# Four of six MLP down products computed by seven block products instead of eight

## The chip, the cores and the metric

One core of one Trainium2 chip. The metric is device time in microseconds (us) of one execution of the kernel; several executions are shown and their median is used.

## The reference, cut to what matters

Two layers on 512 tokens of width 1024, all in float32. The change touches the last product of each layer's gated MLP:

```
u = xn @ w_up                                   # (512, 1024) @ (1024, 5632)
u = causal depthwise convolution of width 3, plus bias
gate, up = split(u)                             # 2816 columns each
h = h + (silu(gate) * up) @ w_down              # (512, 2816) @ (2816, 1024)
```

Around it stand an attention mixer (layer 0) or a pooling mixer (layer 1) and a gated embedding; a final norm ends the kernel. These are as they were.

## The kernel before

Activations lie transposed: features on the 128 partitions, the 512 tokens as columns. TensorE multiplies at reduced precision, so `exact` (L1298) makes each product from three matmuls: every operand is split into a high part (a copy by ScalarE into the reduced format) and a low part (VectorE subtracts the high part from the original), and high x high, high x low and low x high are added up in PSUM.

Weights come as 191 units of 128 x 1024 numbers. SP loads a unit into one of 4 raw slots once VectorE has split the unit 4 places earlier (`load`, L340). ScalarE makes `w_hi` (`split_hi`, L385), VectorE `w_lo` (`split_lo`, L827), TensorE runs the unit's 24 matmuls of 512 columns and counts `unit_done`; VectorE then reads the PSUM bank and counts `evac_done`. Splits run two units ahead (LOOK = 2) in the written order of each engine; there are 4 slots and 4 banks, and an engine that waits holds up all that is behind it in its own order.

The 22 tiles of the MLP are done in three parts (8, 8 and 6 tiles). The up phase of a part has two units a tile (gate and up), four a pass of a loop (`up_body`: L635 for ScalarE, L1155 for VectorE, L1642 for TensorE; the last pass is written out). For each unit VectorE does u = bank x inv (L1162), a `w_lo`, and two convolution taps (L1167, L1172); ScalarE does a `w_hi`, the first tap (L643) and, after the first of the two units, silu (L648). After the second unit VectorE multiplies g = silu x up (L1178), ScalarE copies `g_hi` (L650), VectorE makes `g_lo` (L1180). In the down phase (L1662) each of 8 units is one tile of 128 output features: k = 8 tiles of g, three matmuls each, then VectorE adds the bank into the residual h (L1067).

## Time and profile before

| what | value |
|---|---|
| median of 3 runs | 1097.99 us (1097.59 to 1098.13) |
| the profiled execution | 1097.67 us |
| its span, first to last instruction | 1095.8 us |
| TensorE busy, matmuls | 1087.7 us, 5148 |
| VectorE busy | 717.8 us (66%) |
| ScalarE busy | 515.8 us (47%) |
| mean granted TensorE clock | 0.998 |

The span is what the profile divides by; the execution's own time has about 2 us more around it. PE is TensorE, PEld its weight loads, DVE VectorE, ACT ScalarE, POOL GpSimd. The duration of a matmul in the profile contains its way through the array, so neighbours overlap: the pace is the distance between two starts. "Idle before" names the engine whose signal ended the wait.

### The profile page before, as it was taken

How to read it: one execution, taken by the hardware profiler on the slowest of the kernel's cores; microseconds unless marked ns; L12 is line 12 of the kernel's file. 1: busy time of each engine (PE TensorE's matmuls, PEld its weight loads, DVE VectorE, ACT ScalarE, POOL GpSimd, SP SyncE). 2: the span in 40 equal slices, each digit the busy share in tenths (PEclk: the TensorE clock that was granted, in tenths of full speed). 3: DMA queues.
4: the chain of work that ended last, by engine and by line, in shares of the span. 5: the costliest groups of instructions: out<-in, count | busy, mean ns of one | idle time of the engine just before them, and what ended most of it. 6: DMA issues, size and time to landing. Idle time of an engine off the chain costs nothing.

```text
span 1095.8 us, 14440 instructions
## 1 busy us (share of the span) xinstructions
PE 1087.7 (99%) x5148; PEld 907.7 (83%) x5148; DVE 717.8 (66%) x1103; ACT 515.8 (47%) x777; POOL 27.8 (3%) x86
## 2 busy tenths in 40 slices
PE   9999999999999999999999999999999999999997
PEld 8888888888888888888888889888888888888886
DVE  7567878656774377744777878777437773477636
ACT  6456667554543144421445667444314442244554
POOL 0001101020000000000000000000000000000001
PEclk9999999999999999999999999999999999999999
DMA  9214133332323233332333221332323334233411
GB/s 331 63 58 92 54 96 72 104 102 90 96 96 115 78 96 96 98 117 78 93 108 123 97 92 58 96 99 95 118 80 101 92 105 117 77 95 97 135 59 77
DMA packets 31408, 108.14 MB, mean 99 GB/s; under 512 B 3649, under 2 KB 3649, under 8 KB 31361
## 3 DMA queue, kind: packets, MB, share of 16 engines
q1 hardware_dynamic: 30288, 105.13, 31.1%
q0 software_dynamic: 784, 1.85, 0.6%
q8 instruction: 30, 0.49, 0.2%
q10 hardware_dynamic: 288, 0.53, 0.1%
q14 instruction: 18, 0.14, 0.0%
HBM read 105.39 MB, written 2.11 MB: 98 GB/s over the span
## 4 chain that ended last, share of the span: by engine, by line
PE 99%; DMA 0%; ACT 0%; DVE 0%; issue 0%; DVEq 0%; ACTq 0%
PE bank L1303 31%; PE bank L1305 31%; PE bank L1304 31%; PE bank L1419 2%; PE bank L1323 1%; PE bank L1432 1%; PE bank L1617 0%; DMA gain_and_h<-in_gain_and_x 0%; PE bank L1701 0%; PE bank L1614 0%; PE bank L1357 0%; PE bank L1354 0%; PE bank L1360 0%; PE bank L1339 0%; PE bank L1329 0%; PE bank L1342 0%
## 5 line engine op out<-in xcount | busy, mean ns | idle before, releaser
L1303 PE MATMUL bank<-x_hi,w_hi 128*128 128x512 f32 x896 | 350.2, 391 | 0.0
L1305 PE MATMUL bank<-x_hi,w_lo 128*128 128x512 f32 x896 | 348.8, 389 | 0.0
L1304 PE MATMUL bank<-x_lo,w_hi 128*128 128x512 f32 x896 | 348.7, 389 | 0.0
L833 DVE TENSOR_TENSOR w_lo<-w_raw,w_hi 128x1024 fp32r<-128x1024 f32 (+1 forms) x189 | 226.0, 1197 | 44.5 <-ACT w_hi L393 44.4
L393 ACT ACTIVATE w_hi<-w_raw 128x1024 fp32r<-128x1024 f32 (+1 forms) x189 | 193.8, 1030 | 109.5 <-PE bank L1305 109.5
L1305 PEld LDWEIGHTS bank<-x_hi,w_lo 128*128 128x128 f32 x896 | 168.2, 188 | 35.2
L1303 PEld LDWEIGHTS bank<-x_hi,w_hi 128*128 128x128 f32 x896 | 168.2, 188 | 34.7 <-issue 0.4
L1304 PEld LDWEIGHTS bank<-x_lo,w_hi 128*128 128x128 f32 x896 | 168.3, 188 | 34.5
L1303 PE MATMUL bank<-g_hi,w_hi 128*128 128x512 f32 x352 | 136.9, 389 | 0.0
L1304 PE MATMUL bank<-g_lo,w_hi 128*128 128x512 f32 x352 | 136.9, 389 | 0.0
L1305 PE MATMUL bank<-g_hi,w_lo 128*128 128x512 f32 x352 | 136.9, 389 | 0.0
L643 ACT ACTIVATE c<-u,params 128x512 f32<-128x512 f32 x88 | 71.9, 817 | 106.7 <-DVE u L1162 106.7
L1162 DVE TENSOR_TENSOR u<-bank,inv 128x512 f32<-128x512 f32 x88 | 60.7, 690 | 92.5 <-PE bank L1305 92.4
L1067 DVE TENSOR_TENSOR gain_and_h<-bank,gain_and_h 128x512 f32<-128x512 f32 x56 | 38.6, 689 | 104.3 <-PE bank L1305 104.3
L650 ACT ACTIVATE g_hi<-g 128x512 f32 (+1 forms) x44 | 27.8, 632 | 118.8 <-DVE g L1178 118.8
L1304 PEld LDWEIGHTS bank<-g_lo,w_hi 128*128 128x128 f32 x352 | 66.1, 188 | 13.8
L1305 PEld LDWEIGHTS bank<-g_hi,w_lo 128*128 128x128 f32 x352 | 66.1, 188 | 13.7
L1303 PEld LDWEIGHTS bank<-g_hi,w_hi 128*128 128x128 f32 x352 | 66.1, 188 | 13.7
L1172 DVE SCALAR_TENSOR_TENSOR c<-u,params,c 128x512 f32<-128x512 f32 x88 | 66.1, 752 | 10.3 <-DVE c L1167 1.7
L1167 DVE SCALAR_TENSOR_TENSOR c<-u,params,c 128x512 f32<-128x512 f32 x88 | 66.1, 751 | 2.3 <-ACT c L643 0.9
L648 ACT ACTIVATE s<-c 128x512 f32<-128x512 f32 x44 | 27.8, 632 | 75.2 <-DVE c L1172 75.2
L1180 DVE TENSOR_TENSOR g_lo<-g,g_hi 128x512 f32 (+1 forms) x44 | 30.5, 693 | 38.1 <-ACT g_hi L650 38.1
(237 smaller groups left out, 1169.3 us busy)
## 6 DMA issues: line engine op xcount, KB each, us to landing
w_raw<-in_weights SPq DMA_DIRECT2D x189, 512.0 KB, 3.5
gain_and_h<-in_xT SPq DMA_DIRECT2D x7, 256.0 KB, 5.6
o_inv<-o_rows POOLq DMA_DIRECT2D x7, 256.0 KB, 4.5
out<-emb SPq DMA_DIRECT2D x3, 512.0 KB, 3.0
p_raw<-in_pT SPq DMA_DIRECT2D x1, 1024.0 KB, 10.2
w_raw<-in_weights SPq DMA_DIRECT2D x2, 256.0 KB, 3.7
gain_b<-in_final_gain SPq DMA_DIRECT2D x1, 512.0 KB, 4.2
gain_and_h<-in_gain_and_x ACTq DMA_DIRECT2D x1, 260.0 KB, 3.7
```

The lines of the kernel that those rows point to most:

```text
L393: act.activation(w_hi[s][:, 0:w], w_raw[s][:, 0:w], ACT.Copy).then_inc(hi_done, 1)
L643: act.activation(c32[:, c, :], u32[:, c, PAD:PAD + SEQ], ACT.Identity, scale=tap(layer, 2, j + c * FT), bias=conv_bias(layer, j + c * FT)) ...
L648: act.activation(s32[:, :], c32[:, 0, :], ACT.Silu).then_inc(silu_done, 1)
L833: dve.tensor_tensor(w_lo[s][:, 0:w], w_raw[s][:, 0:w], w_hi[s][:, 0:w].bitcast(F32), ALU.subtract).then_inc(lo_done, 1)
L1067: dve.tensor_tensor(h[:, m, :], src, h[:, m, :], ALU.add).then_inc(evac_done, 1)
L1162: dve.tensor_tensor(u32[:, c, PAD:], bank[2 * v + c][:, :], inv[:, :], ALU.mult).then_inc(evac_done, 1)
L1167: dve.scalar_tensor_tensor(out=c32[:, c, :], in0=u32[:, c, PAD - 1:PAD - 1 + SEQ], scalar=tap(layer, 1, j + c * FT), in1=c32[:, c, :], op0 ...
L1172: dve.scalar_tensor_tensor(out=c32[:, c, :], in0=u32[:, c, PAD - 2:PAD - 2 + SEQ], scalar=tap(layer, 0, j + c * FT), in1=c32[:, c, :], op0 ...
L1180: dve.tensor_tensor(g_lo[:, 2 * a + v, :], g32[:, :], g_hi[:, 2 * a + v, :].bitcast(F32), ALU.subtract).then_inc(glo_done, 1)
L1303: pe.matmul(dst, w1, m1, start=start and i == 0, stop=False)
L1304: pe.matmul(dst, w1, m0, start=False, stop=False)
L1305: last = pe.matmul(dst, w0, m1, start=False, stop=stop and i == len(parts) - 1)
```

## The change

For parts 0 and 1 of both layers the product of w_down and g is taken as 2 x 2 blocks. Output rows are cut into two quads of 4 tiles; within a quad, output tiles and the part's 8 k-tiles are sorted by parity into blocks A11, A12, A21, A22 of the weights, and g into even and odd tiles of the first and second 256 tokens. Seven products stand for the usual eight, with fifteen additions of blocks: four sums of weights (S1 = A21 + A22, S2 = S1 - A11, S3 = A11 - A21, S4 = A12 - S2), four differences of shares of g (T1 to T4), and seven additions out of PSUM. Each step is 2 output tiles x 4 k-tiles x 3 = 24 matmuls of 256 columns; a quad has 7 steps, a part 14. Steps take the place of units in the order of splits (4 slots as before), but only 8 raw units are loaded for the 14.

- VectorE makes the sums of weights inside `seven_lo` (a split of a step) and `first_sum`, `fourth_sum`; ScalarE's `seven_hi` waits for them. `seven_read` adds a bank into two tiles of h, 256 tokens each; of a quad's three banks (X, Z, Y) X collects four steps and Z two, so a later step waits for the read of an earlier one.
- In the up phases of these parts `seven_shares` replaces g and g_lo. Even tile: two products of 256 columns (one half of the tokens each), the difference T1 (256), and 512 columns to split. Odd tile: a product of 512, a pair of differences (T3 and T2, 512), the difference T4 (256), and 1280 columns to split. Parts 0 and 1 look three units ahead, not two.
- SP's loop is written out, the separate first pass of the first up phase of layer 1 goes, the band constants of GpSimd are made in the last part of layer 0, the final gain is loaded in the last part of layer 1, and some buffers share memory in other ways.

The diff, cut to its core:

```diff
+STEPS = ("A11", "S1", "S2", "A12", "S3", "S4", "A22")
+RAWS = ("A11", "A12", "A21", "A22")
+FREED_BY = {"A11": 4, "A12": 6, "A21": 5, "A22": 7}
...
+            if part in SEVEN_PARTS:
+                add(f"down{layer}{part}", QUADS * len(STEPS), KT, QUADS * len(STEPS), QUADS * len(RAWS))
...
+        READS = (("X", 0, 0), ("Z", 1, 1), ("X", 0, 1), ("Y", 0, 0), ("X", 1, 1), ("Z", 0, 1), ("X", 1, 0))
+        SHARE = {"A11": B11, "S1": T1, "S2": T2, "A12": B21, "S3": T3, "S4": B22, "A22": T4}
+        INTO = {"A11": "X", "S1": "Z", "S2": "X", "A12": "Y", "S3": "X", "S4": "Z", "A22": "X"}
+        BANK_OF = ({"X": 4, "Z": 5, "Y": 6}, {"X": 7, "Z": 4, "Y": 5})
...
+            return LOOK + 1 if part in SEVEN_PARTS else LOOK
...
+                sp.wait_ge(lo_done, raw_freed(r - SLOTS))
+                load(r).then_inc(raw_in[raw_slot(r)], 16)
...
+                elif step == "S1":
+                    act.wait_ge(s1_done, nth)
+                    src = w_sum
...
+                act.wait_ge(unit_done, n - SLOTS + 1)
+                act.activation(w_hi[slot_of(n)][:, :], src[:, :], ACT.Copy).then_inc(hi_done, 1)
...
-                    body(0, split_ahead=True)
-                with act.Fori(alone, bodies - 1) as a:
+                with act.Fori(0, bodies - 1) as a:
...
+                n = PHASES[name][0] + u + look_of(int(name[-1]))
...
+                                if part in SEVEN_PARTS and v and c and isinstance(a, int) and a == tiles // 2 - 1:
+                                    split_hi(PHASES[f"down{layer}{part}"][0] + 3)
...
+                                act.wait_ge(t_done, 2 * a + v + nth_seven_tile(layer, part) + 1)
+                                to, src = (slice(B21 * HALF, SHARES * HALF), gt[:, 3 * HALF:]) if v else (
+                                    slice(0, B21 * HALF), gt[:, HALF:3 * HALF])
+                                act.activation(gs_hi[:, a, to], src, ACT.Copy).then_inc(ghi_done, 1)
...
+            def first_sum(name, quad):
+                for block in ("A21", "A22"):
+                    r = quad_raw(name, quad, block)
+                    dve.wait_ge(raw_in[raw_slot(r)], landed(r))
+                a21, a22 = (w_raw[raw_slot(quad_raw(name, quad, b))][:, :] for b in ("A21", "A22"))
+                n = PHASES[name][0] + len(STEPS) * quad
+                if quad:
+                    dve.wait_ge(lo_done, n - 1)
+                dve.tensor_tensor(w_sum[:, :], a21, a22, ALU.add).then_inc(s1_done, 1)
...
+                dve.wait_ge(hi_done, n + 1)
+                dve.tensor_tensor(w_lo[slot_of(n)][:, :], src, w_hi[slot_of(n)][:, :].bitcast(F32),
+                                  ALU.subtract).then_inc(lo_done, 1)
+                if step == "A11" and quad == 0:
+                    first_sum(name, quad)
+                if step == "S1":
+                    dve.wait_ge(lo_done, n + 1)
+                    dve.tensor_tensor(w_sum[:, :], w_sum[:, :], a11, ALU.subtract).then_inc(s2_done, 1)
+                if step == ("S2" if quad else "S1"):
+                    dve.wait_ge(s1_done, nth)
+                    dve.tensor_tensor(a21, a11, a21, ALU.subtract).then_inc(s3_done, 1)
+                if step == "A12" and quad:
+                    fourth_sum(name, quad)
+            def fourth_sum(name, quad):
+                dve.wait_ge(s2_done, combos_before(name, quad) + 1)
+                dve.wait_ge(lo_done, PHASES[name][0] + len(STEPS) * quad + STEPS.index("S2") + 1)
+                a12 = w_raw[raw_slot(quad_raw(name, quad, "A12"))]
+                dve.tensor_tensor(w_sum[:, :], a12[:, :], w_sum[:, :], ALU.subtract).then_inc(s4_done, 1)
+            def seven_read(name, k):
+                n = PHASES[name][0]
+                quad, at = divmod(k, len(READS))
+                b, row, tokens = READS[at]
+                first = GROUP * quad + row
+                dve.wait_ge(unit_done, n + k + 1)
+                if at:
+                    dve.wait_ge(evac_done, result_of(name, k - 1))
...
+                dst = h[:, first:first + 3:2, tokens * HALF:(tokens + 1) * HALF]
+                dve.tensor_tensor(dst, bank[BANK_OF[quad][b]][:, :].rearrange("p (m c) -> p m c", m=2), dst,
+                                  ALU.add).then_inc(evac_done, 1)
...
+                        if ends:
+                            seven_read(down, 0)
+                        dve.wait_ge(silu_done, pair + 1)
+                        dve.wait_ge(conv_done, 2 * pair + 2)
+                        if v == 0:
+                            dve.tensor_tensor(gt[:, 0:HALF], s32[:, HALF:], c32[:, 1, HALF:], ALU.mult).then_inc(gmul_half, 1)
+                            dve.tensor_tensor(gt[:, HALF:SEQ], s32[:, 0:HALF], c32[:, 1, 0:HALF], ALU.mult).then_inc(gmul_done, 1)
+                            dve.wait_ge(gmul_half, nth + 1)
+                            dve.wait_ge(gmul_done, pair + 1)
+                            dve.tensor_tensor(gt[:, SEQ:3 * HALF], gt[:, 0:HALF], gt[:, HALF:SEQ], ALU.subtract).then_inc(t_done, 1)
+                            src, to = gt[:, HALF:3 * HALF], slice(0, B21 * HALF)
+                        else:
+                            dve.tensor_tensor(gt[:, 3 * HALF:5 * HALF], s32[:, :], c32[:, 1, :], ALU.mult).then_inc(gmul_done, 1)
+                            dve.wait_ge(gmul_done, pair + 1)
+                            dve.tensor_tensor(gt[:, 5 * HALF:7 * HALF].rearrange("p (x c) -> p x c", x=2),
+                                              gt[:, 4 * HALF:5 * HALF].rearrange("p (o c) -> p o c", o=1).broadcast_to((P, 2, HALF)),
+                                              gt[:, 0:4 * HALF].rearrange("p (x c) -> p x c", x=2)[:, :, 0:HALF],
+                                              ALU.subtract).then_inc(pair_t, 1)
+                            dve.wait_ge(pair_t, nth + 1)
+                            dve.tensor_tensor(gt[:, 7 * HALF:], gt[:, 3 * HALF:4 * HALF], gt[:, 6 * HALF:7 * HALF],
+                                              ALU.subtract).then_inc(t_done, 1)
+                            src, to = gt[:, 3 * HALF:], slice(B21 * HALF, SHARES * HALF)
+                        if ends:
+                            split_lo(PHASES[down][0] + 3)
+                        dve.wait_ge(ghi_done, pair + 1)
+                        dve.tensor_tensor(gs_lo[:, a, to], src, gs_hi[:, a, to].bitcast(F32), ALU.subtract).then_inc(glo_done, 1)
                     loop(name, up_body)
+                    if part in SEVEN_PARTS:
+                        down = f"down{layer}{part}"
+                        n, steps = PHASES[down][0], QUADS * len(STEPS)
+                        seven_read(down, 1)
+                        split_lo(n + 4)
+                        seven_read(down, 2)
+                        fourth_sum(down, 0)
+                        seven_read(down, 3)
+                        split_lo(n + 5)
+                        for k in range(6, steps + look_of(part + 1)):
+                            split_lo(n + k)
+                            if k - 2 < steps:
+                                seven_read(down, k - 2)
+                            if k == len(STEPS):
+                                first_sum(down, 1)
...
+                    if opens:
+                        pe.wait_ge(lo_done, n + 1)
+                        read_before = {"S2": 1, "S3": 3, "S4": 2, "A22": 5}.get(step)
+                        if read_before:
+                            pe.wait_ge(evac_done, result_of(name, len(READS) * quad + read_before - 1))
+                        elif quad:
+                            pe.wait_ge(evac_done, result_of(name, {"A11": 0, "S1": 6, "A12": 5}[step]))
+                    for m in range(2):
+                        for j in ks:
+                            if quad == 0 and m == 0:
+                                pe.wait_ge(glo_done, pairs + 2 * j + odd + 1)
+                            cols = slice((GROUP * m + j) * P, (GROUP * m + j + 1) * P)
+                            out = dst[:, m * HALF:(m + 1) * HALF]
+                            begins = step in ("A11", "S1", "A12") and m == 0 and j == 0
+                            pe.matmul(out, w1[:, cols], gs_hi[:, j, at_share], start=begins, stop=False, skip_group_check=True)
+                            pe.matmul(out, w1[:, cols], gs_lo[:, j, at_share], start=False, stop=False, skip_group_check=True)
+                            last = pe.matmul(out, w0[:, cols], gs_hi[:, j, at_share], start=False,
+                                             stop=closes and m == 1 and j == ks[-1], skip_group_check=True)
+                    if closes:
+                        last.then_inc(unit_done, 1)
+                early, late = pair_range[:-1], pair_range[-1:]
+                product(0, 0, pair_range, True, True)
+                product(0, 1, pair_range, True, True)
+                product(0, 2, early, True, False)
+                product(0, 3, early, True, False)
+                product(0, 2, late, False, True)
+                product(0, 3, late, False, True)
+                for at in range(4, len(STEPS)):
+                    product(0, at, pair_range, True, True)
+                for at in range(len(STEPS)):
+                    product(1, at, pair_range, True, True)
```

## Rows read from the trace of the kernel before

**Rows 1.** The page: span, busy time by engine, chain that ended last

```profile
span 1095.8 us, 14440 instructions
...
PE 1087.7 (99%) x5148; PEld 907.7 (83%) x5148; DVE 717.8 (66%) x1103; ACT 515.8 (47%) x777; POOL 27.8 (3%) x86
...
PE 99%; DMA 0%; ACT 0%; DVE 0%; issue 0%; DVEq 0%; ACTq 0%
```

**Rows 2.** Timeline of TensorE: first matmul of a down phase, and the first behind it

```profile
331.33 0.39 PE L1303 MATMUL bank<-g_hi,w_hi 128*128 128x512 f32 x1
...
374.85 0.39 PE L1303 MATMUL bank<-x_hi,w_hi 128*128 128x512 f32 x1
```

**Rows 3.** Busy us (and instructions) by engine in an up and a down phase

```profile
core 0: us, PE busy (x) PEld busy (x) DVE busy (x) ACT busy (x) POOL busy (x), PEclk, DMA share, GB/s
...
379.00:466.00 87.00, 87.00 (x386) 72.03 (x385) 62.57 (x79) 36.79 (x46) 0.00 (x0) 1.00 0.31 93
466.00:510.00 44.00, 44.00 (x196) 36.44 (x195) 15.46 (x18) 9.86 (x10) 0.00 (x0) 1.00 0.34 105
```

**Rows 4.** Timeline of TensorE: first and last of 48 pool products of 256 columns

```profile
656.05 0.28 PE L1303 MATMUL bank<-w_hi,g_hi 128*128 128x256 f32 x1
...
661.67 0.28 PE L1305 MATMUL bank<-w_hi,g_lo 128*128 128x256 f32 x1
```

**Rows 5.** Timeline of VectorE: start, duration, operation, idle before, in an up loop

```profile
255.37 0.69 DVE L1162 TENSOR_TENSOR u<-bank,inv 128x512 f32<-128x512 f32 x1 [1.88 <-PE bank L1305]
255.98 1.22 DVE L833 TENSOR_TENSOR w_lo<-w_raw,w_hi 128x1024 fp32r<-128x1024 f32 x1
257.20 0.75 DVE L1167 SCALAR_TENSOR_TENSOR c<-u,params,c 128x512 f32<-128x512 f32 x1
258.10 0.75 DVE L1172 SCALAR_TENSOR_TENSOR c<-u,params,c 128x512 f32<-128x512 f32 x1
258.96 0.69 DVE L1178 TENSOR_TENSOR g<-s,c 128x512 f32<-128x512 f32 x1
260.57 0.69 DVE L1180 TENSOR_TENSOR g_lo<-g,g_hi 128x512 f32 x1 [0.92 <-ACT g_hi L650]
261.18 0.69 DVE L1162 TENSOR_TENSOR u<-bank,inv 128x512 f32<-128x512 f32 x1
```

**Rows 6.** Groups of VectorE by shape: busy us, mean ns, idle before

```profile
L833 DVE TENSOR_TENSOR w_lo<-w_raw,w_hi 128x1024 fp32r<-128x1024 f32 x173 | 210.7, 1219 | 33.5 <-ACT w_hi L393 33.5
...
L1067 DVE TENSOR_TENSOR gain_and_h<-bank,gain_and_h 128x512 f32<-128x512 f32 x56 | 38.6, 689 | 104.3 <-PE bank L1305 104.3
L1178 DVE TENSOR_TENSOR g<-s,c 128x512 f32<-128x512 f32 x44 | 30.5, 692 | 4.6
```

**Rows 7.** The chain in order of time: an addition of 256 columns (piece 8)

```profile
1090.16 0.44 DVE h_tok L1242
```

**Rows 8.** Groups of ScalarE by shape

```profile
L393 ACT ACTIVATE w_hi<-w_raw 128x1024 fp32r<-128x1024 f32 x173 | 180.5, 1049 | 109.5 <-PE bank L1305 109.5
...
L650 ACT ACTIVATE g_hi<-g 128x512 f32 x30 | 19.0, 632 | 82.7 <-DVE g L1178 82.7
```

**Rows 9.** Timeline of ScalarE: silu and the w_hi behind it

```profile
276.51 0.63 ACT L648 ACTIVATE s<-c 128x512 f32<-128x512 f32 x1 [0.84 <-DVE c L1172]
277.04 1.04 ACT L393 ACTIVATE w_hi<-w_raw 128x1024 fp32r<-128x1024 f32 x1
```

**Rows 10.** Timeline of VectorE in the same stretch

```profile
277.13 0.69 DVE L1162 TENSOR_TENSOR u<-bank,inv 128x512 f32<-128x512 f32 x1 [0.66 <-PE bank L1305]
278.12 1.23 DVE L833 TENSOR_TENSOR w_lo<-w_raw,w_hi 128x1024 fp32r<-128x1024 f32 x1 [0.30 <-ACT w_hi L393]
```

**Rows 11.** DMA issues: count, KB each, median us from issue to landing

```profile
w_raw<-in_weights SPq DMA_DIRECT2D x189, 512.0 KB, 3.5
```

**Rows 12.** Timeline of TensorE: its last matmul

```profile
1088.88 0.28 PE L1305 MATMUL bank<-w_hi,x_lo 128*128 128x256 f32 x1
```

**Rows 13.** Busy us by engine and granted clock (PEclk) behind the last matmul

```profile
1090.50:1091.00 0.50, 0.00 (x0) 0.00 (x0) 0.35 (x2) 0.49 (x2) 0.00 (x0) 1.00 1.04 406
1091.00:1091.50 0.50, 0.00 (x0) 0.00 (x0) 0.23 (x2) 0.42 (x2) 0.00 (x0) 0.53 1.03 401
1091.50:1092.00 0.50, 0.00 (x0) 0.00 (x0) 0.38 (x2) 0.21 (x2) 0.00 (x0) 0.50 0.28 103
```

226 lines of the change are left out of this document (160 added, 66 removed).

## The prediction

> **What bounds the kernel now.** I read the page's busy table first: TensorE is busy for 1087.7 of 1095.8 us, and the chain that ended last is TensorE for 99% of the span [rows 1]. So whatever the change takes out of TensorE's stream shortens the run, and whatever makes TensorE wait lengthens it by the whole wait. The timeline of TensorE gives its pace: a down phase of a part with 8 tiles runs from 331.33 to 374.85, 43.52 us for 8 x 8 x 3 = 192 matmuls of 512 columns, 0.2267 us each [rows 2]; the "mean ns of one" in the groups (389) contains the pipeline and is no pace. Then I asked how loaded the helpers are beside it: VectorE is busy 62.6 of 87 us in an up phase and 15.5 of 44 us in a down phase [rows 3]. The change spends just this room, so VectorE's order decides.
>
> **TensorE's own part.** Removed: 192 matmuls of 512 columns, 43.5 us a part. Added: 7 steps x 2 quads x 24 = 336 matmuls of 256 columns. The pool products already run such matmuls, each with weights of its own: 48 of them start between 656.05 and 661.67, 47 gaps of 0.1196 us [rows 4]. 336 x 0.1196 = 40.2 us. That is 3.3 us less a part, 13.4 us for the four. The Trainium skill ("TensorE: Matmul & The Clock Gate", Back-to-back issue gap) gives columns / 2.4 GHz plus 2.5 ns, 109 ns for 256 columns; by it the gain would be 14 us larger, but the trace has 119.6 ns, and I take the trace.
>
> **VectorE in the up phases.** One chain there (one unit) is u, w_lo and two convolution taps: 255.37 to 258.96, 3.6 us with the loop's register waits, 3.4 by the sum of the four durations where the pass is written out. Then g, ScalarE's g_hi and g_lo: 258.96 to 261.18, 2.2 us, 0.92 of it the wait for ScalarE's 0.63 with its two hand-overs [rows 5]. seven_shares replaces these 2.2 us. Durations by size: 512 columns 0.69, 1024 1.22 [rows 6], 256 0.44 [rows 7]; 1280 by the same step 1.48. ScalarE takes 0.63 for 512 and 1.05 for 1024 [rows 8], so 1.26 for 1280. Even tile: two products of 256 (0.9 with the wait behind them), T1 0.44, ScalarE 512 with hand-overs 0.92, gs_lo of 512 0.6: 2.9 us. Odd tile: product 0.8, pair of differences 0.8, T4 0.44, ScalarE 1280 with hand-overs 1.55, gs_lo of 1280 1.4: 5.0 us. One wait more: ScalarE makes w_hi of the second unit only after silu, which waits for the first unit's taps. As long as VectorE is ahead of TensorE this is hidden; when it is late it costs 0.9 us: in a pass of layer 0 that ScalarE held up, the taps ended at 276.5, ScalarE's w_hi began at 277.04 [rows 9], and VectorE's w_lo waited until 278.12, although u had begun at 277.13 only because TensorE was 0.66 late [rows 10].
>
> A late pass of two tiles is therefore 4 x 3.6 + 2 x 0.9 + 2.9 + 5.0 = 24.1 us on VectorE against 4 x 5.44 = 21.8 on TensorE. The first pass starts in step: its second chain waits for TensorE until 5.4 and ends with the shares at 5.4 + 3.6 + 2.9 = 11.9, 1.0 late; the fourth starts with its unit at 16.3 and ends at 25.0, 3.3 late. Then 2.3 more a pass: 5.6, 7.9. The cover is the third unit of lookahead: the fourth pass's first chain makes w_lo of the part's last unit 1.85 us after it starts, and TensorE wants that 10.9 us after the unit that released the chain. So 9 us are hidden, and the up phase itself costs TensorE nothing; at over 9 each further us would be paid in full.
>
> **The joint with the down phase.** Take T = 0 where TensorE could begin the down phase; the fourth pass then begins at -16.3 + 7.9 = -8.4. VectorE's order (operations as above, w_hi on ScalarE between them): first chain until -5.0; u, w_lo of A11 held by its w_hi (ends -2.2), sum S1, taps until 0.3; shares of the even tile, ending 3.3. Third chain: u, w_lo of S1 (5.0), sums S2 and S3 (7.4), taps until 8.9. Last chain: u, w_lo of S2 after its late w_hi (11.8), taps until 13.2; read 0 (13.9); product and T's until 15.6; w_lo of A12 (16.8); gs_lo (18.7). TensorE: A11 needs the even tile's gs_lo at its fourth pair, 2.3 us of waiting, ends 5.2; S1 ends 8.0; S2 adds into A11's bank and so waits for read 0, 5.9 us; A12 waits 0.8 for its w_lo; both end at 20.5, where four steps alone take 11.5. Behind it the order is tight: S3 waits for read 2 (0.6), S4 for its sum, w_hi and w_lo (0.6), S1 of the second quad for read 6, behind which stands a sum whose raw A22 is only released by w_lo of the first A22 and takes 3.5 us to land [rows 11] (1.6), S2 for read 7 (0.6). Sum of waits 12.4; 40.2 + 12.4 = 52.6 us instead of 43.5.
>
> **The clock.** Waits of 2 to 6 us are new for TensorE. In this trace the last matmul starts at 1088.88 [rows 12] and the granted clock is 1.00 until 1091.0, then 0.50 [rows 13], half speed, 1.2 in place of 2.4 GHz. Nothing here shows a fall inside the run. Bounds: nothing, if the waits are too short, up to a doubling of the whole joint. After the wait for read 0, S2's 18 early matmuls at half speed cost 2.2 us more, of which A12's wait already hides 0.8, and some of the next is lost as well: I take 1.0 us a part, near the low end, since before read 0 TensorE waits anyway.
>
> **The rest, taken at nothing.** SP's loop becomes 189 written-out waits and loads; raws are asked for a whole chain or more before use except for that A22. The band constants on GpSimd move to the last part of layer 0 and the load of the final gain to that of layer 1, both with tens of us before their readers; if late, the pool products or the output would wait a few us once. Gone is the special first pass of layer 1.
>
> **Sum.** Per part 52.6 + 1.0 (clock) - 43.5 = 10.1; four parts 40.4. The profiled execution took 1097.7, of which 1095.8 are its span [rows 1], and the median of the runs shown is 1098.0: 1097.7 + 40.4 = **1138 us**. What can be told from no change here is about 0.2%, 2.2 us.
>
> **Rivals.**
> - *Everything stays hidden, faster.* By durations alone VectorE has room: 18.9 of 21.8 us in an up pass, and in a down phase 14 x 1.22 + 8 x 1.22 + 14 x 0.69 = 36.5 of 40.2. If no order made TensorE wait, 13.4 us would be gained: 1084. It decides at 3.3 us of waits a part. Against it: even without any lateness the last chains hold three sums, read 0, an extra w_lo and the shares, and the same walk started in step still leaves 6 us of waits. Chance 0.07; waits of just 3.3, no change, 0.04.
> - *Slower, but VectorE arrives nearly in step.* If w_hi after silu costs nothing, the lag grows by 0.5 us a pass, not 2.3, the fourth pass starts 3.7 us earlier, and a part costs 6.4 us: 1123. With no lag at all the down phase takes 46.3 us: 1109. Chance 0.19.
> - *The clock falls and stays low over the joint.* Each wait then costs some 2.5 us of half speed behind it, two of them on the path: 4 us more a part, 1154. For it: waits as long as the idle stretch after which the clock stood at 0.50. Against: the steps behind the waits are dense. The Trainium skill ("TensorE: Matmul & The Clock Gate", HAM oscillation) warns that a stream with gaps falls to half speed behind each gap; the end of this trace agrees as far as it goes. Chance 0.14.
> - The forecast, 0.56; its own range is 1128 to 1148.
>
> **How the numbers follow.** The likeliest case gives the time. The range 1105 to 1152 takes in the forecast, the second rival with a few us for the walk's roundings below its lower end, and the near part of the third; it leaves out the first. Faster 0.07, same 0.04, slower 0.89.
>
> **What would show it.** Right: TensorE has idle time at A11, S2, A12, S3 and S4 of the first quad and at S1 and S2 of the second, the longest at the first S2's first matmul, released by VectorE's first read of a bank into h; matmuls of 256 columns 0.12 us apart; VectorE busy nearly without a gap in the last two passes of each up phase, its u later behind TensorE from pass to pass; down phases of parts 0 and 1 some 53 us, the other phases as before. Wrong: down phases near 40 us with VectorE waiting for TensorE at every read (first rival), u in step until the last pass (second), matmuls 0.2 us or more apart behind the waits (third). If 256 columns were not 0.12 us, the first term falls.

## The result, and the profile after

The changed kernel takes 1149.58 us (median of 4 runs, 1148.34 to 1150.56) where the kernel before takes 1097.79 beside it: a ratio of 1.0474, 95% interval 1.0461 to 1.0486. It is slower by 51.8 us. Predicted were 1138 us, with a range of 1105 to 1152: the time lies in the range, the direction and the place of the loss are as forecast, and the likeliest value is 11.6 us short.

The page of the kernel after, to be held against [rows 1]:

```profile
span 1147.1 us, 15368 instructions
...
PE 1092.0 (95%) x5724; PEld 936.7 (82%) x5724; DVE 834.0 (73%) x1247; ACT 554.6 (48%) x806; POOL 26.7 (2%) x86
...
PEclk9999999999998999989999999999899998999999
...
PE 64%; DVE 18%; issue 8%; ACT 7%; DMA 2%; DVEq 1%; ACTq 0%
```

The chain that ended last was TensorE for 99%; now it is TensorE for 64%, and VectorE and ScalarE hold a quarter of it. VectorE has got 834.0 - 717.8 = 116.2 us more work, 29 us a part, to save TensorE some 3 us a part. TensorE's share has fallen from 99 to 95%, and the row of its granted clock (PEclk, in tenths for 40 equal slices) has eights, in each of the four changed down phases among other places. Which waits these are, the groups of TensorE's waits say (us in total, times, longest):

```profile
PE bank L1800 <- issue: 22.4, 4, 5.6
PE bank L1800 <- DVE gain_and_h L989: 13.7, 6, 3.4
PE bank L1800 <- DVE gs_lo L1369: 6.5, 4, 2.8
PE bank L1508 <- DVE w_lo L935: 1.9, 2, 1.5
PE bank L1800 <- DVE w_lo L959: 1.3, 4, 0.3
```

All but the fourth row belong to L1800, the block products; the fourth is the up phase of layer 1's first part. Each of the four parts has one wait of 5.6 us. The name "issue" means that the last of the semaphores it waited for was not seen; the timeline of VectorE below names it. The longest of the second row, 3.4 us, is at S1 of the second quad; the third row is A11's. (Part 00 below means layer 0, part 0; part 11 layer 1, part 1.)

One joint in order of time. First TensorE: its first block product (T = 331.83, as 331.33 in [rows 2]), the last matmul before S2, the first of S2, two of those behind it, where the pace changes back, and the first matmul of the next up phase.

```profile
331.83 0.28 PE L1800 MATMUL bank<-gs_hi,w_hi 128*128 128x256 f32 x1
...
339.07 0.28 PE L1802 MATMUL bank<-gs_hi,w_lo 128*128 128x256 f32 x1
344.95 0.56 PE L1800 MATMUL bank<-gs_hi,w_hi 128*128 128x256 f32 x1 [5.60 <-issue]
...
345.51 0.41 PE L1802 MATMUL bank<-gs_hi,w_lo 128*128 128x256 f32 x1
345.73 0.41 PE L1800 MATMUL bank<-gs_hi,w_hi 128*128 128x256 f32 x1
...
350.63 0.28 PE L1802 MATMUL bank<-gs_hi,w_lo 128*128 128x256 f32 x1
350.74 0.28 PE L1800 MATMUL bank<-gs_hi,w_hi 128*128 128x256 f32 x1
...
386.78 0.40 PE L1508 MATMUL bank<-x_hi,w_hi 128*128 128x512 f32 x1
```

The down phase lasts 386.78 - 331.83 = 54.95 us in place of 43.52. TensorE stands still for 5.9 us ahead of S2, and then its matmuls come 0.21 to 0.22 us apart; from 350.63 on they come 0.12 apart again. The windows of the same stretch (length; busy us and count for PE, PEld, DVE, ACT, POOL; granted clock) say why:

```profile
343.00:344.90 1.90, 0.00 (x0) 0.00 (x0) 1.86 (x4) 0.19 (x1) 0.00 (x0) 0.70 0.00 0
344.90:350.00 5.10, 5.05 (x24) 5.08 (x25) 4.83 (x7) 2.22 (x2) 0.00 (x0) 0.50 0.21 61
350.00:351.00 1.00, 1.00 (x8) 1.00 (x8) 1.00 (x2) 0.00 (x0) 0.00 (x0) 0.70 0.53 213
351.00:354.00 3.00, 2.88 (x25) 2.71 (x24) 1.45 (x3) 0.00 (x0) 0.00 (x0) 1.00 0.00 0
```

The granted clock falls to 0.50, that is 1.2 in place of 2.4 GHz, while TensorE still waits, and is back within the slice that begins at 350. The columns also show what TensorE waited for: VectorE is busy throughout (1.86 of 1.90). Its timeline (start, duration, operation, idle before), in one stretch from the loop to the second quad:

```profile
275.18 0.68 DVE L1316 TENSOR_TENSOR u<-bank,inv 128x512 f32<-128x512 f32 x1
...
299.02 0.68 DVE L1316 TENSOR_TENSOR u<-bank,inv 128x512 f32<-128x512 f32 x1
...
322.85 0.68 DVE L1316 TENSOR_TENSOR u<-bank,inv 128x512 f32<-128x512 f32 x1
...
327.76 1.23 DVE L959 TENSOR_TENSOR w_lo<-w_raw,w_hi 128x1024 fp32r<-128x1024 f32 x1 [1.05 <-ACT w_hi L482]
...
333.66 0.69 DVE L1369 TENSOR_TENSOR gs_lo<-gt,gs_hi 128x512 fp32r<-128x512 f32 x1 [0.69 <-ACT gs_hi L741]
...
341.57 1.23 DVE L959 TENSOR_TENSOR w_lo<-w_sum,w_hi 128x1024 fp32r<-128x1024 f32 x1 [1.04 <-ACT w_hi L482]
...
344.16 0.68 DVE L989 TENSOR_TENSOR gain_and_h<-bank,gain_and_h 128x512 f32<-128x512 f32 x1
...
358.57 1.22 DVE L959 TENSOR_TENSOR w_lo<-w_raw,w_hi 128x1024 fp32r<-128x1024 f32 x1
360.14 0.69 DVE L989 TENSOR_TENSOR gain_and_h<-bank,gain_and_h 128x512 f32<-128x512 f32 x1 [0.36 <-PE bank L1802]
363.26 1.22 DVE L947 TENSOR_TENSOR w_sum<-w_raw 128x1024 f32<-128x1024 f32 x1 [2.42 <-DMA w_raw<-in_weights]
```

The three u are the first chains of the second, third and fourth pass: 23.84 us apart, where TensorE needs 87.09 / 4 = 21.77 for a pass. The gs_lo of the even tile at 333.66 ends A11's wait. Read 0 (L989) at 344.16 ends the wait of S2: 344.16 + 0.68 is 344.84, and S2 starts at 344.95. The last line is the second quad's first sum, which waits for its raw block.

### The profile page after: what moved, and what is told of

It reads as the page before. It is cut to its first block, busy times and chain, and to the rows that moved or that the text cites. A ratio compares the mean times of both kernels' runs of the same rounds, so it can differ in the third digit from the quotient of the medians.

```text
span 1147.1 us, 15368 instructions
## 1 busy us (share of the span) xinstructions
PE 1092.0 (95%) x5724; PEld 936.7 (82%) x5724; DVE 834.0 (73%) x1247; ACT 554.6 (48%) x806; POOL 26.7 (2%) x86
## 3 DMA queue, kind: packets, MB, share of 16 engines
q1 hardware_dynamic: 30288, 105.13, 28.7%
## 4 chain that ended last, share of the span: by engine, by line
PE 64%; DVE 18%; issue 8%; ACT 7%; DMA 2%; DVEq 1%; ACTq 0%
PE bank L1508 17%; PE bank L1510 17%; PE bank L1509 17%; DVE c L1325 3%; DVE c L1320 3%; PE bank L1800 3%; PE bank L1801 3%; PE bank L1802 3%; DVE w_lo L959 2%; DMA w_raw<-in_weights 2%; ACT c L729 2%; DVE w_lo L935 2%; ACT w_hi L482 2%; ACT gs_hi L741 2%; PE bank L1624 1%
## 5 line engine op out<-in xcount | busy, mean ns | idle before, releaser
L1508 PE MATMUL bank<-x_hi,w_hi 128*128 128x512 f32 x896 | 350.6, 391 | 1.9 <-DVE w_lo L935 1.9
L935 DVE TENSOR_TENSOR w_lo<-w_raw,w_hi 128x1024 fp32r<-128x1024 f32 (+1 forms) x157 | 186.9, 1192 | 62.9 <-ACT w_hi L458 62.7
L1508 PEld LDWEIGHTS bank<-x_hi,w_hi 128*128 128x128 f32 x896 | 168.2, 188 | 37.0 <-issue 3.1
L458 ACT ACTIVATE w_hi<-w_raw 128x1024 fp32r<-128x1024 f32 (+1 forms) x157 | 161.0, 1027 | 33.6 <-PE bank L1802 20.8
L1800 PE MATMUL bank<-gs_hi,w_hi 128*128 128x256 f32 x448 | 134.0, 299 | 44.4 <-issue 22.4
L1801 PE MATMUL bank<-gs_lo,w_hi 128*128 128x256 f32 x448 | 131.7, 294 | 0.0
L1802 PE MATMUL bank<-gs_hi,w_lo 128*128 128x256 f32 x448 | 131.4, 293 | 0.0
L1800 PEld LDWEIGHTS bank<-gs_hi,w_hi 128*128 128x128 f32 x448 | 91.1, 203 | 48.6 <-issue 39.0
L1801 PEld LDWEIGHTS bank<-gs_lo,w_hi 128*128 128x128 f32 x448 | 91.3, 204 | 0.2
L1802 PEld LDWEIGHTS bank<-gs_hi,w_lo 128*128 128x128 f32 x448 | 91.0, 203 | 0.0
L741 ACT ACTIVATE gs_hi<-gt 128x512 f32 (+3 forms) x32 | 30.5, 954 | 124.6 <-DVE gt L1363 63.6
L1325 DVE SCALAR_TENSOR_TENSOR c<-u,params,c 128x512 f32<-128x512 f32 x88 | 66.3, 753 | 10.2 <-DVE c L1320 1.2
L1369 DVE TENSOR_TENSOR gs_lo<-gt,gs_hi 128x512 f32 (+3 forms) x32 | 35.0, 1093 | 33.4 <-ACT gs_hi L741 33.4
## 6 DMA issues: line engine op xcount, KB each, us to landing
p_raw<-in_pT SPq DMA_DIRECT2D x1, 1024.0 KB, 10.6
```

Of the source, the lines that this page charges most:

```text
L458: act.activation(w_hi[s][:, 0:w], w_raw[raw_slot(r)][:, 0:w], ACT.Copy).then_inc(hi_done, 1)
L935: dve.tensor_tensor(w_lo[s][:, 0:w], w_raw[raw_slot(raw_of(n))][:, 0:w], w_hi[s][:, 0:w].bitcast(F32), ALU.subtract).then_inc(lo_done, 1)
L1325: dve.scalar_tensor_tensor(out=c32[:, c, :], in0=u32[:, c, PAD - 2:PAD - 2 + SEQ], scalar=tap(layer, 0, j + c * FT), in1=c32[:, c, :], op0 ...
L1508: pe.matmul(dst, w1, m1, start=start and i == 0, stop=False)
L1800: pe.matmul(out, w1[:, cols], gs_hi[:, j, at_share], start=begins, stop=False, skip_group_check=True)
L1801: pe.matmul(out, w1[:, cols], gs_lo[:, j, at_share], start=False, stop=False, skip_group_check=True)
```

## The experiments

Times are medians, each beside the kernel before on the same chip (1097.4 to 1097.8). Two measures of the traces are used below, summed over the four changed down phases and worked out from the starts of TensorE's block products: **idle** (starts 0.29 us or more apart, less the regular 0.12) and **slow** (the rest of the four phases above 160.7 us, that is 4 x 336 x 0.1196). For the kernel after they are 48.8 and 12.3 us, which with 160.7 make the 221.8 us of its four down phases. Of the 12.3 us, 10.3 are runs of matmuls some 0.21 us apart, the half clock; the remaining 2 are mostly single starts of some 0.2 us right behind a wait. (With the dummies, which fill waits, idle has no like.) Idle and slow are those of the one profiled execution, the times are medians: the profiled execution of "w_hi ahead of silu" took 1125.8 us, 4.7 more than its median and the slowest of its four, and that of "no T's" 1119.6, 2.4 more.

| kernel | us | ratio (95%) | idle | slow |
|---|---|---|---|---|
| after | 1149.6 | 1.0474 (1.0461 to 1.0486) | 48.8 | 12.3 |
| dummies while S2 waits | 1148.0 | 1.0466 (1.0449 to 1.0484) | | 7.7 |
| no T's | 1117.1 | 1.0163 (1.0141 to 1.0186) | 24.7 | 10.0 |
| no weight sums | 1114.5 | 1.0151 (1.0134 to 1.0168) | 18.6 | 8.1 |
| neither | 1089.1 | 0.9921 (0.9904 to 0.9937) | 1.1 | 0.8 |
| raw order | 1135.9 | 1.0350 (1.0333 to 1.0368) | 37.1 | 11.6 |
| read 0 early | 1146.0 | 1.0437 (1.0419 to 1.0454) | 45.4 | 14.8 |
| w_hi ahead of silu | 1121.1 | 1.0210 (1.0193 to 1.0227) | 28.7 | 10.2 |
| these three | 1111.2 | 1.0115 (1.0098 to 1.0132) | 18.2 | 8.3 |
| and sums on GpSimd | 1127.3 | 1.0270 (1.0256 to 1.0285) | 33.0 | 10.6 |
| three, S3's sum later | 1114.2 | 1.0154 (1.0140 to 1.0168) | 20.6 | 7.1 |
| and reads first | 1108.6 | 1.0103 (1.0088 to 1.0119) | 16.2 | 7.0 |
| and A12 first | 1112.0 | 1.0136 (1.0119 to 1.0153) | 16.6 | 8.6 |

**Theory.** VectorE's added work, and the w_hi that stands behind silu, make VectorE late; TensorE waits at the joint, and the clock falls behind the waits. **Rivals:** the block products themselves are slow; or it is one of the helpers' parts alone (T's, sums, a landing).

### The work of the helpers, taken out

Without the T's (the shares of T are replaced by shares of B, and with the differences go their copies and splits: every tile has one copy and one split of 512 columns):

```diff
-        SHARE = {"A11": B11, "S1": T1, "S2": T2, "A12": B21, "S3": T3, "S4": B22, "A22": T4}
+        SHARE = {"A11": B11, "S1": T1, "S2": B22, "A12": B21, "S3": B21, "S4": B22, "A22": B21}
...
-                            dve.tensor_tensor(gt[:, SEQ:3 * HALF], gt[:, 0:HALF], gt[:, HALF:SEQ], ALU.subtract).then_inc(t_done, 1)
...
+                        dve.tensor_tensor(src, s32[:, :], c32[:, 1, :], ALU.mult).then_inc(gmul_done, 1)
```

> The T differences are left out: each tile has one product of 512 columns, one copy and one split of 512, as in the kernel before; S2, S3, A22 and S1 multiply by undiffered shares. Matmuls, sums of weights and reads stay. Theory: an up pass takes VectorE 18.8 to 20.6 us of 21.8, so it reaches the joint in step; the sums of weights and read 0 alone leave 2 to 3 us at S2 and 3 us behind, no fall of the clock; down phases 45 to 47 us, total 1104 to 1112. Rival (the order at the joint, S2 in A11's bank, is the cause whatever comes before): down phases stay over 50 us, total over 1128.

Without the sums (raw blocks in their place):

```diff
+STANDS_FOR = {"S1": "A21", "S2": "A22", "S3": "A21", "S4": "A12"}
...
-                    src = w_sum
+                    r = quad_raw(name, quad, STANDS_FOR[step])
+                    act.wait_ge(raw_in[raw_slot(r)], landed(r))
+                    src = w_raw[raw_slot(r)]
...
-                if step == "A11" and quad == 0:
-                    first_sum(name, quad)
```

> The four sums of weights are left out (S1 uses A21, S2 A22, S3 A21, S4 A12 as loaded), the shares with their differences stay. Theory: VectorE is as late at the start of the last pass, but three sums (3.5 us) lie no longer before read 0 and none before S1 of the second quad: the wait at S2 falls from 5.8 to about 2.5 us, the one at the second S1 from 3.1 to under 0.5; down phases 44 to 48 us, total 1106 to 1122 (the upper end if the clock still falls). Rival (lateness from the shares alone): down phases over 52 us, total over 1136.

And without either:

> Both left out, the T differences and the sums of weights; TensorE's matmuls and the 14 reads stay. Theory: no wait over 1 us, down phases 40 to 42 us, total 1085 to 1094, faster than before: what seven products are worth on TensorE when nothing holds it up. Rival (256-column matmuls or bank waits cost by themselves): down phases 44 us or more, total over 1100.

Without the T's 1117.1 us, above what was expected; without the sums 1114.5, as expected; without both 1089.1, faster than before, as expected. In the last one the waits of TensorE have no row of the block products left (the whole list):

```profile
PE bank L1550 <- POOL ones L861: 1.0, 1, 1.0
PE bank L1507 <- ACT x_hi L499: 0.5, 1, 0.5
```

Its four down phases take 40.64 or 40.65 us each, 336 x 0.1196 = 40.2 and 0.45 of rest, with hardly a matmul at half clock. So the block products are not slow: 43.52 - 40.65 = 2.9 us a part are really gained, 11.5 us in all, and the rival falls. (The median is only 8.3 us shorter than that beside it: in the profiled execution 2.6 us more pass ahead of the first up phase, which starts at 246.79 in place of 244.24 us. That loss lies in the first 10 us of the program, which this edit does not touch.) By the formula of the Trainium skill ("TensorE: Matmul & The Clock Gate", Back-to-back issue gap) for the gap of an isolated matmul, 256 columns would take an estimated 109 ns; this trace does not agree: its starts are 0.12 us apart. The two helper parts are worth 32.5 and 35.1 us alone, but 60.5 together: neither alone is the cause, and they do not add, since each half still leaves waits of 3 to 5 us with half speed behind them: without the T's at the second S1, without the sums at S2.

### The clock

```diff
                 product(0, 1, pair_range, True, True)
+                for _ in range(46):
+                    pe.matmul(bank[7][:, 0:HALF], x_hi[:, 0, 0:P], x_hi[:, 0, 0:HALF], start=True, stop=True)
```

> 46 matmuls of 256 columns on x_hi into an unused bank stand between S1 and S2 of each part's first quad; their results are not used. They fill the wait for read 0 (46 x 0.12 = 5.5 us of 5.8) so that TensorE isn't idle there. Theory (VectorE's order sets the joint, the clock adds to it): granted clock 1.00 all through, S2's first 27 matmuls 0.12 us apart in place of 0.213; A12 then waits for its w_lo, so about 2 us a part come back, 1139 to 1143 us. Rival (the clock is the main loss): the waits behind shrink too, 25 us or more come back, under 1125. Rival (the clock is nothing): 1147 to 1152.

1148.0 us: the expected gain did not come, and the time is that of the rival by which the clock is nothing. That is not what the trace shows, though. The dummies did what they were for, S2 runs at a granted clock of 1.00. But S2 is then finished earlier than VectorE can follow, and A12 and the late halves wait; in part 00 the second S1 starts 35.7 us after the phase does (37.0 in the kernel after), a gain of 1.3 us (0.6 to 2.0 over the four parts). There TensorE waits 3.28 us in any case, and now the clock falls behind that wait, which it did not in part 00 of the kernel after. Windows of part 00, the wait and what stands behind it:

```profile
365.00:366.00 1.00, 0.00 (x0) 0.00 (x0) 0.96 (x2) 0.00 (x0) 0.00 (x0) 1.00 0.00 0
366.00:367.30 1.30, 0.00 (x1) 0.03 (x1) 1.15 (x2) 0.72 (x1) 0.00 (x0) 0.73 0.00 0
367.30:373.00 5.70, 5.70 (x27) 5.70 (x28) 5.33 (x6) 2.41 (x4) 0.00 (x0) 0.50 0.03 6
```

So the half speed behind S2 is worth about 1.3 us a part net, near the 1.0 that was predicted; a second fall, at the second S1, was not predicted at all; in this run it comes in three parts of four, in the kernel after in two.

### Three causes, one at a time

**The raw blocks' order.** Second quad A11, A22, A21, A12, and A12's place released by the sum for S4:

```diff
 RAWS = ("A11", "A12", "A21", "A22")
+RAWS_OF = (RAWS, ("A11", "A22", "A21", "A12"))
...
-                sp.wait_ge(lo_done, raw_freed(r - SLOTS))
+                was = sum_freed(r - SLOTS)
+                if was:
+                    sp.wait_ge(s4_done, was)
+                else:
+                    sp.wait_ge(lo_done, raw_freed(r - SLOTS))
```

> One part undone: the second quad's raw weights are loaded in the order A11, A22, A21, A12, and A12's raw place is released by the last sum that reads it (s4) and not by the w_lo of S4, so that A22 of the second quad, which its first sum needs, is issued earlier. Theory (the landing of that raw block sets TensorE's wait ahead of the second S1, 3.1 to 3.5 us after the change): the DMA waits of 2.4 to 2.8 us ahead of the second quad's first sum go, TensorE's wait there falls from about 3.3 to about 0.8 us, and with it the falls of the clock that follow it; 2.5 to 3.5 us a part, 1135 to 1141 us. Rival (VectorE's order of work or read 2 sets that wait, and the landing is only the last of several equal ones): less than 2 us, 1147 to 1151.

1135.9 us, as the theory has it. The row of waits for VectorE's reads, above 13.7 us with a longest of 3.4, is now

```profile
PE bank L1811 <- DVE gain_and_h L1000: 3.4, 8, 0.5
```

and VectorE has no wait for a raw block in any sum. What the second S1 waited for was the landing of A22.

**Read 0 right behind the last u,** where VectorE has 1 us of idle time:

```diff
                                 dve.tensor_tensor(u32[:, c, PAD:], bank[2 * v + c][:, :], inv[:, :],
                                                   ALU.mult).then_inc(evac_done, 1)
+                                if part in SEVEN_PARTS and v and c and isinstance(a, int) and a == tiles // 2 - 1:
+                                    seven_read(f"down{layer}{part}", 0)
...
-                            seven_read(down, 0)
```

> One step moved: VectorE's addition of read 0 (the one that frees the first pool buffer) stands right behind the u of the last unit, where VectorE waits about 1 us for ScalarE's w_hi, and no longer behind the w_lo of S2. Theory (the 5.8 us that TensorE waits ahead of S2 are the place of read 0 in VectorE's order): the wait falls to about 3.7 us and the clock falls less often, 2 to 3 us a part, 1133 to 1142 us. Rival (the wait is the length of VectorE's chain to S2's own w_lo, whatever stands behind it): the wait stays above 5 us, 1146 to 1151.

1146.0 us: a miss, with the rival's time, though its mechanism is there. S2's wait falls to 3.5 us and is now that for its own w_lo:

```profile
342.61 0.58 PE L1800 MATMUL bank<-gs_hi,w_hi 128*128 128x256 f32 x1 [3.52 <-DVE w_lo L959]
```

But the clock falls as before, A12 waits 0.8 us instead, and the second S1 waits up to 5 us: idle time falls by 3.4 us, slow time rises by 2.5. VectorE's sum of work decides when the first quad is done; moving one step inside it gives little.

**w_hi of the second unit ahead of silu,** on ScalarE:

```diff
-                                look_hi(name, 2 * v + c, a)
+                                if c == 0 or part not in SEVEN_PARTS:
+                                    look_hi(name, 2 * v + c, a)
...
+                                if c == 0 and part in SEVEN_PARTS:
+                                    look_hi(name, 2 * v + 1, a)
```

> One order changed on ScalarE, in the up phase of parts 0 and 1: w_hi of a pass's second unit is made ahead of silu of its first unit. Theory (VectorE comes late to the joint because the w_lo of each pass waits about 1 us, twice, for a w_hi that stands behind silu, and not only because of the added shares): the stalls of 1.05 us go, a pass is late by some 0.5 us and not by 2.3, TensorE's wait for A11 at the joint goes and the wait ahead of S2 falls under 2 us; the down phases take 46 to 47 us, the up phase of part 0 of layer 1 loses its 2.5 us; 1108 to 1120 us. Rival (the shares' own time on VectorE makes it late, and the stall only moves to another instruction): 1135 to 1150 us.

1121.1 us, 1 us above the expectation, 28.5 less than the kernel after: the largest of the three causes, each undone by itself. The same three u, in this kernel:

```profile
277.00 0.68 DVE L1319 TENSOR_TENSOR u<-bank,inv 128x512 f32<-128x512 f32 x1
...
298.87 0.68 DVE L1319 TENSOR_TENSOR u<-bank,inv 128x512 f32<-128x512 f32 x1
...
320.74 0.68 DVE L1319 TENSOR_TENSOR u<-bank,inv 128x512 f32<-128x512 f32 x1
```

They are 21.87 us apart in place of 23.84: VectorE loses 0.1 us a pass on TensorE and no longer 2.1, for the waits of 1.05 us for w_hi, two a pass, are gone (0.15 us of one is left). The shares' own time is nearly affordable; what was not is the wait of an in-order engine for a small operation that another engine had queued behind something that waits for the first. What stays in the profiled execution is the joint: 1.4 to 1.5 us ahead of S2 in three parts and 3.4 in part 10, and the second S1, where the raw block now is late by up to 4.7 us.

**All three:**

> The three edits together (order of the raw loads, place of read 0, w_hi ahead of silu). Theory (the waits have these three separate causes, and the block products themselves are not slower than the plain ones): down phases of 42 to 44 us beside 43.5 of the kernel before, hardly any fall of the clock, 1092 to 1101 us. Rival (VectorE's sum of work at the joint sets it, and moving the work only moves the waits): 1115 to 1135 us.

1111.2 us, between the two expectations. The single gains are 13.7 + 3.6 + 28.5 = 45.8 us, together they are 38.4. Down phases take 46.0 to 48.5 us, and what is left at the joint is one wait of 2.4 us, from start to start, with half clock behind it, and in part 10 one of 2.1 ahead of that, at S2.

### What is left: VectorE's sums at the joint

The four weight sums moved to GpSimd:

> The three edits of the run before together, and the four sums of weight blocks of a quad moved from VectorE to GpSimd, which does nothing in these phases. Theory (what is left at the joint, 2.4 us a part ahead of S2 by VectorE's w_lo and the falls of the clock that follow, is VectorE's sum of work there, of which the three first sums are 3.7 us): the wait goes if GpSimd takes under some 2.5 us for a sum of 128 x 1024; down phases of 41 to 43 us beside 46.3, 1088 to 1097 us. Rival (GpSimd takes 3 us or more for such a sum, so that S2, S3 and S4 wait for their sums one after the other, or it lengthens VectorE's operations beside it): down phases of 47 us or more, 1112 us or more.

The edit gives GpSimd the four sums of a quad, in the order S1, S3, S2, S4, with the same semaphores; A11's raw place is released by the sum for S2:

```diff
+                    pool.tensor_tensor(w_sum[:, :], a21, a22, ALU.add).then_inc(s1_done, 1)
...
-                dve.tensor_tensor(w_sum[:, :], a21, a22, ALU.add).then_inc(s1_done, 1)
```

1127.3 us: the rival is right, slower by 16 us than with the sums on VectorE. Timelines of both engines in this kernel, at sums of part 00:

```profile
326.02 2.51 POOL L919 TENSOR_TENSOR w_sum<-w_raw 128x1024 f32<-128x1024 f32 x1 [133.08 <-DMA w_raw<-in_weights]
...
335.70 2.85 POOL L925 TENSOR_TENSOR w_sum<-w_sum,w_raw 128x1024 f32<-128x1024 f32 x1 [4.36 <-DVE w_lo L990]
...
356.60 3.23 POOL L919 TENSOR_TENSOR w_sum<-w_raw 128x1024 f32<-128x1024 f32 x1 [12.27 <-DVE w_lo L990]
```

```profile
325.55 0.74 DVE L1336 SCALAR_TENSOR_TENSOR c<-u,params,c 128x512 f32<-128x512 f32 x1
326.32 2.77 DVE L1341 SCALAR_TENSOR_TENSOR c<-u,params,c 128x512 f32<-128x512 f32 x1
...
335.54 0.75 DVE L1336 SCALAR_TENSOR_TENSOR c<-u,params,c 128x512 f32<-128x512 f32 x1
336.32 2.78 DVE L1341 SCALAR_TENSOR_TENSOR c<-u,params,c 128x512 f32<-128x512 f32 x1
...
357.52 0.69 DVE L1003 TENSOR_TENSOR gain_and_h<-bank,gain_and_h 128x512 f32<-128x512 f32 x1
358.13 2.78 DVE L990 TENSOR_TENSOR w_lo<-w_raw,w_hi 128x1024 fp32r<-128x1024 f32 x1
```

GpSimd takes 2.4 to 3.3 us for a sum that takes VectorE 1.22. And VectorE's tap that starts inside such a sum, 0.75 us elsewhere, takes 2.77: it ends (329.09, 339.10) about 0.55 us behind the sum (328.53, 338.55). So for a sum of 1.22 that it is rid of, VectorE pays 2 us where a tap or a product of g starts inside it, and 1.3 to 1.9 where a w_lo does (1.22 alone, 2.78 at 358.13). An addition that takes one operand from PSUM keeps its 0.69 beside such a sum (357.52). The Trainium skill ("SBUF — State Buffer", Who interferes with whom) says so: a VectorE instruction with two inputs in SBUF and a GpSimd instruction that reads SBUF exclude one another; this trace agrees, with 2.77 beside 0.75 us. How the 16 us divide between GpSimd's longer sums and VectorE's longer operations was not tried.

Then three orders on VectorE. S3's sum moved behind the w_lo of S2:

```diff
-                if step == ("S2" if quad else "S1"):
+                if step == "S2":
```

> The three edits together, and the sum for S3 in the first quad (1.22 us on VectorE) moved from ahead of the w_lo of S2 to behind it. VectorE's work up to the w_lo of A12 is the same, so the wait of 2.4 us ahead of S2 should become two of some 1.2 us, ahead of S2 and ahead of A12. Theory (the clock falls behind one long wait; two short ones of the same sum leave it at full speed): no fall at the joints of parts 00, 01 and 11, where the run before has one of 3.4 us each, so 1.2 to 1.7 us less a part; down phases of 44.3 to 45.1 us beside 46.3, 1104 to 1107 us. Rival (the fall goes with the sum of the idle time there, however it is cut): falls as before, 1109.5 to 1112 us.

with the sums behind the reads in the second quad, and the sum for S4 ahead of read 2:

```diff
+                        fourth_sum(down, 0)
                         seven_read(down, 2)
-                        fourth_sum(down, 0)
...
+                            if len(STEPS) <= k < steps:
+                                sums_behind(n + k)
```

> As the run beside it, and in addition three sums of VectorE moved behind a read or ahead of one: in the second quad each sum stands behind the read that follows its w_lo, and in the first quad the sum for S4 stands ahead of read 2. Theory (the last waits of 0.6, 0.74 and 0.67 us ahead of S4, of the second S1 and of the second S2 are the order of sums and reads on VectorE): these three go, 1.5 to 2.0 us a part less than beside it; down phases of 42.4 to 43.6 us, as long as the 43.5 of the kernel before, 1095 to 1101 us. Rival (the sums themselves come late then, and S2 and S3 of the second quad wait for them): within 2 us of the run beside it.

and the w_lo of A12 ahead of the last taps, S3's sum ahead of the last gs_lo, two sums of the second quad ahead of reads:

```diff
-                            split_lo(PHASES[down][0] + 3)
+                            third_sum(down, 0)
...
+                                    split_lo(PHASES[f"down{layer}{part}"][0] + 3)
...
+                            if k == len(STEPS):
+                                first_sum(down, 1)
```

> In the two runs before, TensorE's long wait at the joint (2.4 and 2.9 us) ends with VectorE's w_lo of A12, not of S2, so splitting it failed by where the sum was put. Here, on top of the version with reads first: the w_lo of A12 stands right behind that of S2 and ahead of the last taps and products, the sum for S3 stands ahead of the last gs_lo, and in the second quad the first sum and the sum for S2 stand ahead of a read. VectorE is busy without a gap from 14 us before the joint until S3 of the first quad, so its total still makes TensorE wait some 2 to 3 us, but in two or three pieces of 1 to 2 us (late half of S2, S3). Theory (the clock falls behind one long wait and not behind short ones): no falls at the joints of parts 00, 01 and 11, the 0.7 us of the second quad gone; down phases of 42.6 to 43.8 us beside 45.5, 1095 to 1101 us. Rival (the fall goes with the joint's sum of idle time): 44.3 to 45.3 us, 1103 to 1107 us.

All three miss. The first rested on a misreading: the wait of 2.4 us that the run with three edits has left was taken for S2's, but it is A12's. Timeline of TensorE in that run, and VectorE's w_lo of A12:

```profile
342.15 0.39 PE L1814 MATMUL bank<-gs_hi,w_hi 128*128 128x256 f32 x1 [2.14 <-DVE w_lo L973]
```

```profile
340.88 1.22 DVE L973 TENSOR_TENSOR w_lo<-w_raw,w_hi 128x1024 fp32r<-128x1024 f32 x1
```

The early part of S2 (18 matmuls, 2.15 us) had already run; 340.88 + 1.22 = 342.10 releases A12. Counting matmuls from the start of the phase would have told. The second gains 5.5 us on the first, by the waits of S4 and of the second S1; the second S2 still waits (starts 0.69 us apart). The third does cut the long wait, and is no faster; timeline of TensorE and the windows:

```profile
344.92 0.40 PE L1833 MATMUL bank<-gs_hi,w_hi 128*128 128x256 f32 x1 [2.17 <-DVE gs_lo L1398]
...
348.44 0.55 PE L1833 MATMUL bank<-gs_hi,w_hi 128*128 128x256 f32 x1 [0.77 <-issue]
```

```profile
345.00:352.00 7.00, 6.23 (x29) 5.96 (x30) 6.30 (x7) 3.07 (x3) 0.00 (x0) 0.51 0.61 190
```

These rows are part 00's: waits of 2.4 and 1.2 us by the starts, and the clock stands at half for nearly 7 us behind the first, where the run before has one wait of 2.9 us and half clock for some 3.4. (In part 01 the second wait, 1.0 us, comes at full clock again.) Idle time is the same (16.2 and 16.6), slow time is larger. So the theory of the clock in these expectations is not borne out: here a wait of 2.4 us had a fall behind it, and cutting the long wait in two did not avoid it. Pieces all as short as the 1 to 2 us that were expected did not come about, so what those would do stays open. Its rival's times missed as well.

No kernel here that computes the whole product beats the one before. The best ordering (1108.6 us) is still slower by 1.0%, and only the kernel that leaves out the T's and the sums is faster, by 0.8%.

## Why the prediction was right, and where it was short

1. **TensorE's own part: right.** 40.2 us predicted for 336 matmuls, 40.65 a phase where nothing makes it wait.
2. **VectorE's lateness: right.** Predicted 3.3, 5.6 and 7.9 us at the start of the last three passes, 2.3 more each; by the three u of the kernel after, against TensorE's ends, it is 3.2, 5.3 and 7.4, 2.1 more each. The part of w_hi behind silu was predicted as 1.8 us a pass and is two waits of 1.05. The up phase of part 00 takes 87.09 us, as predicted: the lookahead hides it.
3. **The second rival's price: right.** For the case that w_hi behind silu costs nothing it has 1123 us; the run that makes just this true takes 1121.1.
4. **The joint: right in sum, in part by luck.** 12.4 us of waits a part predicted, 48.8 / 4 = 12.2 measured; the sum agrees because A11, A12 and S3 came out 1.9 us smaller in part 00 and the second S1 1.5 larger. In part 00, less the regular 0.12: A11 1.5 (2.3 predicted), S2 5.8 (5.9), A12 none (0.8, covered by S2's half speed), S3 0.3 (0.6), S4 0.5 (0.6), second S1 3.1 (1.6), second S2 0.5 (0.6). **The one mis-sized wait** is the second S1: its cause was named (the raw A22 released by the w_lo of the first A22), and the landing takes the 3.5 us of [rows 11] (359.79 to 363.26). But the chain up to it comes later: by the walk the second S1 starts 34.8 us into the phase (20.5, four steps of 2.87 and waits of 0.6, 0.6 and 1.6), here it starts after 37.0, and of these 2.2 us 1.3 go when S2 runs at full clock (35.7 with the dummies).
5. **The clock: mis-sized, the largest error.** Taken was 1.0 us a part, near the low end. Slow time is 12.3 / 4 = 3.1 us a part. Behind S2 15 to 26 starts are some 0.21 apart in place of 0.12, 26 x 0.094 = 2.4 us in part 00, and in parts 01 and 11 there is a second fall, behind the second S1 (16 starts, 1.5 us), that the prediction did not have. The argument that VectorE would hide much of it holds at S2 (1.3 net, by the run with dummies) and not behind the second quad's wait. The third rival has this case, two falls on the path, with 1154 us, and its time is nearer than the forecast's. By the term itself both are about as far off: 2 x 2.5 = 5.0 us a part, for which the prediction shows no row, and 1.0, against 3.1 measured; and the rival's second fall came in two parts of four. The Trainium skill ("TensorE: Matmul & The Clock Gate", HAM oscillation) warns of a stream with gaps that falls to half speed behind each. The trace agrees at every S2 (granted clock 0.50 behind 5.9 us), and at only two of four second S1. Nor is it the same in each execution: the four of the kernel without the T's take 1113.0, 1116.0, 1118.3 and 1119.6 us, at mean granted clocks of 0.995, 0.991, 0.991 and 0.987.
6. **Part 0 of layer 1: left out, 2.5 us.** The up phase of part 10, with the stretch ahead of it, takes 167.7 us where it should take 165.2. VectorE's timeline there, its first chain of the layer:

```profile
714.44 0.69 DVE L1316 TENSOR_TENSOR u<-bank,inv 128x512 f32<-128x512 f32 x1 [0.22 <-DVE u L1302]
716.49 1.23 DVE L935 TENSOR_TENSOR w_lo<-w_raw,w_hi 128x1024 fp32r<-128x1024 f32 x1 [1.36 <-ACT w_hi L458]
```

It starts late, behind the norm, and the 9 us of cover are used up: TensorE waits twice for w_lo within the phase (the row of L1508 above, 1.9 us; 2.2 by the starts) and then 3.0 us at A11. The prediction took the removal of layer 1's special first pass, which spared ScalarE one w_hi just there, at nothing. With w_hi ahead of silu the phase is back at 165.2, and without the T's too, though in both the special pass is gone as well. So its removal alone costs nothing, and the 2.5 us need the late passes; whether restoring it would help a kernel whose passes are late was not tried and stays open.

The sum: predicted 4 x (-3.3 + 12.4 + 1.0) = 40.4. Measured -13.4 + 48.8 + 12.3 = 47.7, and 2.5 for part 10 and 0.5 that the first up phase starts later: 50.7 of the 51.3 us between the two spans (1147.1 - 1095.8).

## What to carry to other kernels

A product that saves the bound engine 7% of a phase by giving the next engine 29 us of work is paid for at the joint, where that engine's own backlog, its reads and the new sums meet in one queue: walk that queue in order before counting busy shares. Look first for an in-order engine that waits for a small operation queued on another engine behind something that waits for the first; here that one order, undone by itself, was worth 28.5 of 51.8 us, more than the 13.4 us that the whole change could gain. Price each new wait of TensorE with and without half-speed matmuls behind it, since here much the same wait had them in one part and not in another, and identify a wait by counting matmuls from the start of the phase, not by the order that the code suggests.

## What the runs showed of the hardware

- The clock fell behind waits of 2.4 us (every joint of the run with three edits) and 5.9 us, from start to start, yet not behind all waits of 3.3 to 3.7: in the kernel after it fell at the second S1 of parts 01 and 11 and not at those of 00 and 10, with nearly equal waits. At half clock (granted 0.50) the 256-column matmuls come 0.213 us apart, at full clock 0.120.
- A VectorE operation on two SBUF operands that starts within a GpSimd addition is held to its end: 2.77 in place of 0.75 us for a tap of 512 columns, 2.6 to 3.1 in place of 1.22 for a w_lo. Work given to an idle GpSimd was not free.
- VectorE's differences of 1280 columns take 1.49 us and ScalarE's copies 1.27, as the step from 512 to 1024 columns gave them.
